# Expert gather in pairs: rounded products with one-hots in four phases, and later token turns

## The edit

The tokens are kept as a high and a low part (HTOK_HI, HTOK_LO), both rounded, and the one-hot is rounded and holds two experts side by side, 192 columns. One gather serves two experts and is cut into four phases of two chunks each: the products with the high part go to one bank, those with the low part to the other, so HE_HI and HE_LO are plain copies of the two banks. In the stream the phases stand in steps 9 to 12 of every second expert; ahead of the stream the first pair alternates between two sets of banks. In the route the turns of the tokens stand four chunks behind the logits, and the low part of the stream's slab 1 moves from the middle of the norm to its end.

```diff
-SCATTER_AT, TURN_AT, ONEHOT_AT, GATHER_AT = 2, 7, 8, 12
+
+SCATTER_AT, TURN_AT, ONEHOT_AT, GATHER_AT = 2, 7, 8, 9
+PHASES = DC // 2
+PAIRS = N_EXPERTS // 2
...
-        HTOK = at("HTOK", 152, [P, 2, D])
-        HE_HI = at("HE_HI", 132, [P, 2, DC, SLOTS], F32R)
-        HE_LO = at("HE_LO", 138, [P, 2, DC, SLOTS], F32R)
+        HTOK_HI = at("HTOK_HI", 152, [P, 2, D], F32R)
+        HTOK_LO = [at(f"HTOK_LO{t}", kb_, [P, D], F32R) for t, kb_ in enumerate((112, 144))]
+        HE_HI = [at(f"HE_HI{i}", kb_, [P, DC, SLOTS], F32R) for i, kb_ in enumerate((132, 138, 160))]
+        HE_LO = [at(f"HE_LO{i}", kb_, [P, DC, SLOTS], F32R) for i, kb_ in enumerate((135, 141, 163))]
...
-        ONEHOT = at("ONEHOT", 177, [P, 2, SLOTS])
-        WEIGHTED = at("WEIGHTED", 178, [P, 2, SLOTS])
+        ONEHOT = at("ONEHOT", 177, [P, 2, 2, SLOTS], F32R)
+        WEIGHTED = at("WEIGHTED", 188, [P, 2, SLOTS])
...
+        first_gath = [gath, down]
...
+                def turn(k):
+                    half, c = divmod(k, 4)
+                    for t in range(2):
+                        i = 2 * half + t
+                        ins = nc.tensor.transpose(tokens[i][:, P * c:P * c + P], H[:, k, S + P * t:S + P * t + P], ident)
+                        if c == 3 and i < 3:
+                            filled(ins, ("turn", i))
+                        elif c == 3:
+                            ins.then_inc(last_turn, 1)
+
+
                 for k in range(DC):
                     pe.wait_ge(h_ready[1, 2], k + 1)
                     lo = VEC_COLS["rw"][0] + N_EXPERTS * k
@@ -1193,14 +1210,10 @@
                                  VEC[:, lo:lo + N_EXPERTS], start=k == 0, stop=k == DC - 1)
                         if k == DC - 1:
                             filled(ins, ("logit", t))
-                    half, c = divmod(k, 4)
-                    for t in range(2):
-                        i = 2 * half + t
-                        ins = nc.tensor.transpose(tokens[i][:, P * c:P * c + P], H[:, k, S + P * t:S + P * t + P], ident)
-                        if c == 3 and i < 3:
-                            filled(ins, ("turn", i))
-                        elif c == 3:
-                            ins.then_inc(last_turn, 1)
+                    if k >= 4:
+                        turn(k - 4)
+                for k in range(4, DC):
+                    turn(k)
...
-            def gather(n, tokens=(None, None)):
-
-                pe.wait_ge(onehot_ready, n + 1)
+            def gather_phase(j, out, experts=2):
+
+                n = experts * SLOTS
                 for b in range(2):
-                    if tokens[b] is not None:
-
-                        pe.wait_ge(tokens[b], 2)
-                    for c in range(4):
+                    for c in range(2):
                         for t in range(2):
-                            ins = mm(gath[b][:, SLOTS * c:SLOTS * c + SLOTS],
-                                     HTOK[:, t, P * (4 * b + c):P * (4 * b + c) + P], ONEHOT[:, t, :],
+                            col = P * (2 * j + c)
+                            src = (HTOK_HI[:, t, col:col + P], HTOK_LO[t][:, col:col + P])[b]
+                            ins = mm(out[b][:, n * c:n * c + n], src, ONEHOT[:, t, 0:experts, :],
                                      start=t == 0, stop=t == 1)
                     ins.then_inc(gathered, 1)
...
+                    rows = PHASES * (e // 2) if g == 0 and e % 2 == 0 else None
+                    up_half(n, 0, parts(("up", n, 0)), e % 3, rows)
                     if n:
                         turn_hidden(n - 1, n)
-                    up_half(n, 1, parts(("up", n, 1)), e % 2, 2 * e + 1 if g == 0 else None)
-                    if g == GATHER_AT and e + 1 < N_EXPERTS:
-                        if e:
+                    up_half(n, 1, parts(("up", n, 1)), e % 3, rows)
+                    if e % 2 and e + 1 < N_EXPERTS and GATHER_AT <= g < GATHER_AT + PHASES:
+                        j = g - GATHER_AT
+                        if j == 0:
 
                             pe.wait_ge(x_added, 4 * e)
-                        gather(e + 1)
+                            pe.wait_ge(onehot_ready, (e + 1) // 2 + 1)
+                        else:
+
+                            pe.wait_ge(he_ready, PHASES * ((e + 1) // 2) + j)
+                            pe.wait_ge(he_lo_ready, PHASES * ((e + 1) // 2) + j)
+                        gather_phase(j, gath)
...
-            gather(0, (htok_act, htok_dve))
+            pe.wait_ge(onehot_ready, 1)
+            for j in range(PHASES):
+                if j % 2 == 0:
+
+                    pe.wait_ge(htok_act, j + 2)
+                    pe.wait_ge(htok_dve, j + 2)
+                if j >= 2:
+
+                    pe.wait_ge(he_ready, j - 1)
+                    pe.wait_ge(he_lo_ready, j - 1)
+                gather_phase(j, first_gath[j % 2])
...
-            def gathered_out(n, he):
-                for b in range(2):
-                    act.wait_ge(gathered, 2 * n + b + 1)
-                    af(HE_HI[:, he, 4 * b:4 * b + 4, :],
-                       gath[b][:, 0:4 * SLOTS].rearrange("p (c n) -> p c n", c=4), ACT.Copy).then_inc(he_ready, 1)
+            def gathered_out(made, j, places, src):
+
+                act.wait_ge(gathered, made)
+                rows = src[:, 0:2 * len(places) * SLOTS].rearrange("p (c e n) -> p c e n", c=2, e=len(places))
+                for n, place in enumerate(places):
+                    ins = af(HE_HI[place][:, 2 * j:2 * j + 2, :], rows[:, :, n, :], ACT.Copy)
+                ins.then_inc(he_ready, 1)
...
+            for i in range(4):
+                half, t = divmod(i, 2)
+                if i < 3:
+                    key = ("turn", i)
+                    wait_full(act, key)
+                    src = acc(key)
+                else:
+                    act.wait_ge(last_turn, 1)
+                    src = turned[1]
+                af(HTOK_HI[:, t, 512 * half:512 * half + 512], src[:], ACT.Copy).then_inc(htok_act, 1)
             act.wait_ge(routed, 1)
             af(EX[:], R1[:], ACT.Exp).then_inc(ex_ready, 1)
+            stream_high(2)
+            for j in range(PHASES):
+                gathered_out(2 * j + 1, j, (0, 1), first_gath[j % 2][0])
             stream_high(3)
-            gathered_out(0, 0)
...
-                    if key == (1, 2) and c == 2:
-                        stream_low_part(dve, v, 1, moe_lo_ready)
...
+                token_low_part(0)
+                token_low_part(1)
...
-                onehot(0)
-                for i in range(2, 4):
-                    t = i - 2
-                    if t == 0:
-                        wait_full(dve, ("turn", i))
-                        src = acc(("turn", i))
-                    else:
-                        dve.wait_ge(last_turn, 1)
-                        src = turned[1]
-                    v.tensor_copy(HTOK[:, t, 512:1024], src[:]).then_inc(htok_dve, 1)
-                    dve.wait_ge(htok_dve, t + 1)
-                    if t == 0:
-                        dve.sem_inc(freed(("turn", i)), 1)
+                onehot((0, 1))
+                token_low_part(2)
+                token_low_part(3)
...
+            def token_low_part(i):
+
+                half, t = divmod(i, 2)
+                dve.wait_ge(htok_act, i + 1)
+                if t:
+
+                    dve.wait_ge(last_turn, 1)
+                src = acc(("turn", i)) if i < 3 else turned[1]
+                cols = slice(512 * half, 512 * half + 512)
+                v.tensor_tensor(HTOK_LO[t][:, cols], src[:], HTOK_HI[:, t, cols].bitcast(F32), ALU.subtract)\
+                    .then_inc(htok_dve, 1)
+                dve.wait_ge(htok_dve, i + 1)
+                if i < 3:
+                    dve.sem_inc(freed(("turn", i)), 1)
+
+            def onehot(experts, again=0):
 
                 iota = const("iota")[:, SLOTS * again:SLOTS * (again + 1)]
-                for t in range(2):
-                    ins = v.tensor_scalar(ONEHOT[:, t, :], iota, POS[:, t, bass.ds(e, 1)], None, ALU.is_equal)
+                for n, e in enumerate(experts):
+                    for t in range(2):
+                        ins = v.tensor_scalar(ONEHOT[:, t, n, :], iota, POS[:, t, bass.ds(e, 1)], None, ALU.is_equal)
                 ins.then_inc(onehot_ready, 1)
...
+            def gathered_out(made, j, places, src):
+
+                dve.wait_ge(gathered, made)
+                rows = src[:, 0:2 * len(places) * SLOTS].rearrange("p (c e n) -> p c e n", c=2, e=len(places))
+                for n, place in enumerate(places):
+                    ins = v.tensor_copy(HE_LO[place][:, 2 * j:2 * j + 2, :], rows[:, :, n, :])
+                ins.then_inc(he_lo_ready, 1)
...
+                        if e % 2:
+
+                            dve.wait_ge(gathered, 2 * PHASES * ((e + 1) // 2))
+                            onehot((e + 1, e + 2))
                         weighted(e + 1)
...
+            stream_low_part(dve, v, 1, moe_lo_ready)
```

(89 more changed lines are left out.)

## The computation

```python
def moe_swiglu(h, router_w, router_b, w1, w3, w2):
    logits = (h @ router_w).astype(jnp.float32) + router_b.astype(jnp.float32)
    top_val, top_idx = lax.top_k(logits, TOP_K)
    top_p = jax.nn.softmax(top_val, axis=-1)
    combine = jnp.sum(jax.nn.one_hot(top_idx, N_EXPERTS, dtype=jnp.float32) * top_p[..., None], axis=-2)
    out = jnp.zeros_like(h)
    for e in range(N_EXPERTS):
        out = out + combine[..., e:e + 1].astype(h.dtype) * swiglu(h, w1[e], w3[e], w2[e])
    return out
```

## Baseline

| | before |
|---|---|
| median of 3 runs | 2148.01 us (2147.7 to 2150.66) |
| profiled execution, its own time | 2146.91 us |
| its span | 2145.1 us |
| TensorE products busy | 2068.9 us (96%) |
| VectorE busy | 1232.8 us (57%) |
| ScalarE busy | 1107.5 us (52%) |
| DMA, mean over the span | 235 GB/s |

### Its profile

How to read it: one execution, slowest core, us unless ns; L and a number is a source line. 1 busy time by engine, 2 the same in 40 slices (tenths; PEclk the granted TensorE clock), 3 DMA queues, 4 the chain that set the end, 5 groups by cost and what they waited for, 6 DMA issues and landing times.

```text
span 2145.1 us, 26757 instructions
## 1 busy us (share of the span) xinstructions
PE 2068.9 (96%) x10910; PEld 1593.8 (74%) x10911; DVE 1232.8 (57%) x1325; ACT 1107.5 (52%) x1203; POOL 424.0 (20%) x145
## 2 busy tenths in 40 slices
PE   5999999989999997999989999999999999999997
PEld 3875788878888886959976777777777777777775
DVE  2246233230100105364558888888888888888886
ACT  4236422252222225165446767666676666667665
POOL 3300344455445455105510000000000000000000
PEclk7999999989999998999979999999999999999999
DMA  7347322222222222274549989998999999999993
GB/s 310 121 176 276 121 99 99 90 106 99 98 98 99 98 79 100 77 298 167 180 181 349 369 335 357 349 346 340 358 364 341 351 344 349 346 353 362 342 348 127
DMA packets 69777, 504.16 MB, mean 235 GB/s; under 512 B 7760, under 2 KB 7888, under 8 KB 9104
## 3 DMA queue, kind: packets, MB, share of 16 engines
q1 hardware_dynamic: 69264, 500.01, 62.3%
q0 software_dynamic: 384, 2.36, 0.3%
HBM read 501.29 MB, written 1.05 MB: 234 GB/s over the span
## 4 chain that ended last, share of the span: by engine, by line
PE 88%; issue 4%; POOL 3%; ACT 2%; DMA 2%; DVE 1%; SPq 0%; DVEq 0%; POOLq 0%; ACTq 0%
PE bank L813 26%; PE bank L815 26%; PE bank L814 26%; POOL w_lo L482 3%; DMA slab<-in_w_in 2%; PE bank L845 1%; PE turned L1021 1%; PE pv_bank L1039 1%; PE turned L1246 1%; PE bank L1222 1%; PE turned L1222 1%; PE bank L1263 1%; PE turned L1263 1%; ACT PR L1530 0%; PE bank L997 0%
## 5 line engine op out<-in xcount | busy, mean ns | idle before, releaser
L523 DVE TENSOR_TENSOR moe_lo<-moe_slab,moe_hi 128x2048 fp32r<-128x2048 f32 x336 | 762.8, 2289 | 115.6 <-ACT moe_hi L1668 115.1
L1668 ACT ACTIVATE moe_hi<-moe_slab 128x2048 fp32r<-128x2048 f32 x336 | 629.6, 1907 | 0.1
L482 POOL TENSOR_TENSOR w_lo<-slab,w_hi 128x2048 fp32r<-128x2048 f32 (+2 forms) x88 | 361.3, 4108 | 592.1 <-ACT w_hi L1415 592.0
L813 PE MATMUL bank<-moe_hi,HE_HI 128*96 128x512 f32 x896 | 359.5, 401 | 0.2 <-DVE moe_lo L523 0.2
L815 PE MATMUL bank<-moe_hi,HE_LO 128*96 128x512 f32 x896 | 352.8, 394 | 0.0
L814 PE MATMUL bank<-moe_lo,HE_HI 128*96 128x512 f32 x896 | 351.5, 392 | 0.0
L813 PE MATMUL bank<-H_HI,w_hi 128*128 128x512 f32 (+1 forms) x880 | 322.6, 367 | 15.2 <-POOL H_LO L725 13.8
L814 PE MATMUL bank<-H_LO,w_hi 128*128 128x512 f32 (+1 forms) x880 | 320.7, 364 | 0.0
L815 PE MATMUL bank<-H_HI,w_lo 128*128 128x512 f32 (+1 forms) x880 | 320.1, 364 | 0.0
L1415 ACT ACTIVATE w_hi<-slab 128x2048 fp32r<-128x2048 f32 (+1 forms) x88 | 165.7, 1888 | 152.2 <-PE bank L815 145.5
L775 POOL TENSOR_TENSOR OUT<-OUT,RINVF 128x256 f32<-128x256 f32 x2 | 1.6, 816 | 1047.8 <-DVE RINVF L2319 1047.8
(11 more groups left out here) (216 smaller groups left out, 2618.5 us busy)
## 6 DMA issues: line engine op xcount, KB each, us to landing
moe_slab<-in_moe_up SPq DMA_DIRECT2D x224, 1024.0 KB, 5.6
moe_slab<-in_moe_w SPq DMA_DIRECT2D x112, 1024.0 KB, 5.3
slab<-in_w_in SPq DMA_DIRECT2D x38, 1024.0 KB, 4.8
slab<-in_ffn_w SPq DMA_DIRECT2D x30, 1024.0 KB, 4.8
slab<-in_w_mod SPq DMA_DIRECT2D x20, 1024.0 KB, 6.1
side_slab<-in_w_mod SPq DMA_DIRECT2D x20, 1024.0 KB, 8.6
start_slab<-in_w_mod SPq DMA_DIRECT2D x8, 1024.0 KB, 17.7
slab<-in_w_proj SPq DMA_DIRECT2D x8, 1024.0 KB, 4.8
```

What stands on the lines that cost most here:

```text
L482: engine.tensor_tensor(lo, raw, hi.bitcast(F32), ALU.subtract).then_inc(done, 1)
L523: engine.tensor_tensor(moe_lo[n][:], moe_slab[k % MOE_RING][:], moe_hi[n][:].bitcast(F32), ALU.subtract)\
L813: mm(out, lhs[0], rhs[0], start=start, stop=False)
L1668: af(moe_hi[k % MOE_SPLIT][:], moe_slab[k % MOE_RING][:], ACT.Copy).then_inc(moe_hi_ready, 1)
```

## On the chip

Slower: a run takes 0.98% more time than it did.

The changed kernel takes 2169.59 us (median; 2165.97 to 2173.14) against 2148.48 us before (median of four executions): a ratio of 1.0098, 95% interval 1.0086 to 1.011. The profiled execution took 2170.49 us with a span of 2168.7 us.

The account below looks back on a forecast made before the run. The prediction took TensorE to bound the kernel from 1125 to 2120 us. It summed 13.9 us saved in the stream and 2 us ahead of it to about 16 us, giving 2133 us, range 2127 to 2164 us.

Parts of the forecast that it names:

- What leaves TensorE's queue should leave the time: Stream, 1125 to 2120 us: work taken off TensorE, busy 994.8 of 995 us, shortens the time while DMA share stays under one.
- VectorE's copies to be harmless: Gathers: VectorE's evictions stay about as long as today's; VectorE has 856 us of work in the stream.
- 13.9 us saved in the stream by cheaper gathers: Stream: seven gathers, 24.4 us, become three pairs of 3.5 us, 10.6 us, at 0.11 us a product.
- The strongest way to the other side: Gathers: 192-column rounded products at a quarter rate, about 0.36 us each, giving about 2165 us; chance of slower by over 0.2%: 0.24.
- 2 us earlier ahead of the stream: Norm and route: moved low part and turns give about 2.5 us, less 0.5 us for the longer one-hot.
- the first pair, put at about 5.5 us: Ahead of the stream: the first pair's gather stays near 5.5 us, against 5.48 us for the first gather before.
- Slab transfers as a limit: Stream: DMA share rises from 0.92 to about 0.94; the saving holds as long as it stays under one.

## Review

### Why the prediction was wrong

The kernel went from 2148.48 to 2169.59 us where 2133 us was predicted. The main cause is a new wait: in the stream of experts TensorE waits nine times 2.4 us for VectorE's copies of the gather phase before, 21.6 us in the trace, and runs at the lower clock behind each wait. With the two copies moved ahead of the next slab's low part in VectorE's order, and nothing else touched, the kernel took 2131.57 us.

- **"What leaves TensorE's queue should leave the time": the step that failed.** The prediction held VectorE's copies to be harmless because they take about as long as before; they do (four times 0.61 us for a pair, against four times 0.55 us for the two gathers before). It did not ask when TensorE needs them. Before, nothing asked for a gather's banks again soon. With four phases that share two banks, each phase asks for the copies of the last one a step later, and in VectorE's order these stood behind a low part of 2.29 us that itself waited 1.45 us for ScalarE. TensorE was there 2.4 us too early. The Trainium skill, page "PSUM — Partial Sum Buffer", section "Engine vs sequencer instructions", says that the queue of VectorE is strictly first in, first out; the trace agrees: the copies' data lay ready while VectorE sat idle 1.45 us for the instruction ahead of them.
- **What a wait costs: a term that was missing.** Against the kernel with the copies moved, the stream of the change is 36.5 us longer (1028.41 to 991.92), 4.05 us in the mean for each of nine waits. With the waits filled by useless products it is 14.1 us shorter than that of the change (1014.31 to 1028.41), 1.57 us in the mean for each: that is the share of the clock. The other 2.5 us are the wait itself. The granted clock was 0.98 over the stream with the waits idle, and 1.00 with them filled; in a slow stretch behind an idle wait the products of 512 columns came every 0.43 us, the lower of the two levels (1.2 and 2.4 GHz), instead of every 0.23 us. The share is a mean only: behind seven of the waits the granted clock was 0.79 to 0.82 over 8 to 9 us, behind one 0.64, and behind one of the same length 1.00. The Trainium skill, page "TensorE: Matmul & The Clock Gate", section "HAM oscillation — how this bites in real kernels", describes a like pattern, in which waits for transfers between bursts of products make the clock fall again and again; the trace agrees in the pattern for eight of the nine waits, but the waits of that section are longer than the 2.42 us that were enough here, and the measurement decides.
- **13.9 us saved in the stream by cheaper gathers: right in size, and hidden.** Eight rounded products with 192 columns took 0.87 us, 0.11 us each, as estimated. With the waits taken away the stream was 13.0 us shorter than before (991.92 against 1004.96). In the change this is in the sum as well: 13 us gained and 36.5 us lost make the 23.5 us by which its stream is longer. The medians of the kernel before and of that with the copies moved differ by 16.5 us (2148.06 to 2131.57); the 3.5 us beyond the stream are not explained, and the executions of one kernel spread by up to 5.8 us.
- **The strongest way to the other side: wrong in its mechanism.** It took rounded products below 256 columns to stream at a quarter of the rate, about 0.36 us each. They took 0.11 us. It also put 9 us more on the first pair, which no row supported; the pair took 1.0 us more than the first gather before (6.47 against 5.48). Its 2165 us lay near the measured time only by chance.
- **2 us earlier ahead of the stream: not reached.** From VectorE's first product of the last norm to the gather the time fell from 17.57 us (1099.89 to 1117.46) to 15.73 us (1100.83 to 1116.56), 1.8 us, and 1.1 to 1.8 us in the traces of the three kernels tried with the same order ahead of the stream. But the first pair, put at about 5.5 us, took 6.47 us: the granted clock over it was 0.54, and 0.63 over the first gather before. In this execution the norm also began 0.9 us later. So the stream began at 1123.03 us instead of 1122.94.
- **Slab transfers as a limit: they were none.** With the waits gone the DMA share around the first gather in the stream was 0.92, and TensorE was busy for all of that stretch.

### What to carry to other kernels

When a piece of work on the critical engine is cut into phases that share a buffer, look up where the emptying of the buffer stands in the other engine's order, not how long it takes: here 0.61 us of copies behind a 2.29 us instruction turned a 13 us gain into a loss. A small urgent instruction belongs in front of a long one that will wait anyway; where the order can't be changed on that side, let the critical engine ask one block later. And price a wait of TensorE with the slower products that can follow it, not with its own length alone: here 1.57 us in the mean on top of 2.4 us.

### What the runs showed of the hardware that was not expected

A wait of TensorE of only 2.42 us, after a stretch at the full clock with no idle time, was enough for the clock to fall: the eight products behind it took 1.76 us instead of 0.87 us. It did not fall alike behind all nine waits of 2.39 to 2.42 us: five times at once, three times only 1.4 to 1.7 us after the wait, and once not at all (granted clock 1.00 over the next 8.84 us); what decides between these is not shown. The price behind a wait, 1.57 us in the mean, was about two thirds of the wait. Useless products in the wait kept the clock at 1.00 and took 11 us off the kernel's time (2169.59 to 2158.5 us) without shortening the stall. Rounded products with 192 columns and 128 columns of weights followed each other every 0.11 us, about as close as those with 256 columns (0.12 us), so at these sizes a quarter fewer columns bought little.
